# Gated linear attention units: mask and states on VectorE ahead of the gate products, two banks for keys and queries, decay exponentials after the key copy

## The edit

On DVE the four gate operations of unit j leave round j and go into round j + 1, between its second and third state; the scan goes to the end of the round. On PE the queries get bank 4, the keys keep bank 1, and the two gate halves take bank 1 and bank 4 in the other order, with waits to match: `q` no longer waits for `kiT`, while `k` and `q` wait for the gate products of the last unit. On ACT the exponentials `Ei` and `Ed` go from ahead of the squares to behind the key copy, right before the gate's sigmoid. On POOL `dec` is copied a round later, the two writes to yT stand between the `Sb` of the next round, and the weight transfers are issued at the end of a round instead of its start. No operation is added or dropped.

```diff
@@ pool_gla
+        def y(j, v2):
+            n, h, tg = 2 * (16 * b + j) + v2, j // NG, j % NG
+            e.wait_ge(s.d_gg, n + 1)
+            e.wait_ge(s.d_ot, n + 1)
+            e.tensor_tensor(self.yT[:, 2 * h + v2, tg * 512:(tg + 1) * 512], self.tt[v2][:], self.sg[v2][:], op=ALU.mult
+                            ).then_inc(s.q_yg, 1)
...
                     e.tensor_scalar(self.Sb[g % 8], self.state[g % 2], self.dec[jg % 3][:, i:i + 1], 1.0, op0=ALU.mult,
                                     op1=ALU.mult).then_inc(s.q_S, 1)
+                    if j >= 1 and i in (1, 2):
+                        y(j - 1, i - 1)
+            if j % 4 == 0 and j // 4 + 1 < 4:
+                for n in ("qk", "gv", "gg"):
+                    self.wload(e, (n, b, j // 4 + 1))
+            if j == 4:
+                self.owload(e, self.d["odd_out_w"][0:1024, :], 4 + 2 * b)
+        y(15, 0)
+        y(15, 1)
@@ pe_gla
-            if rg > 0:
-                e.wait_ge(s.d_q, rg)
             if r >= 2:
-                e.wait_ge(s.d_gg, 2 * rg - 2)
+
+                e.wait_ge(s.d_gg, 2 * rg - 3)
+            elif r == 1:
+                e.wait_ge(s.d_k, rg)
             self.pe_proj(e, banks[1], w[:, :, 128:256], tg).then_inc(s.p_k, 1)
...
-            e.wait_ge(s.d_k, rg + 1)
-            self.pe_proj(e, banks[1], w[:, :, 0:128], tg).then_inc(s.p_q, 1)
+            if r >= 2:
+                e.wait_ge(s.d_gg, 2 * rg - 2)
...
+            self.pe_proj(e, banks[4], w[:, :, 0:128], tg).then_inc(s.p_q, 1)
...
-            if v2 == 1:
-                e.wait_ge(s.d_q, jg + 2 if j < 15 else jg + 1)
-            if jg > 0:
+            if j < 15:
+
+                e.wait_ge(s.d_k if v2 == 0 else s.d_q, jg + 2)
+            else:
                 e.wait_ge(s.d_gg, 2 * jg - 1 + v2)
-            self.pe_proj(e, banks[4 if v2 == 0 else 1], w[:, :, v2 * 128:(v2 + 1) * 128], tg).then_inc(s.p_gg, 1)
+            self.pe_proj(e, banks[1 if v2 == 0 else 4], w[:, :, v2 * 128:(v2 + 1) * 128], tg).then_inc(s.p_gg, 1)
@@ dve_gla
                 state(j, 0)
                 state(j, 1)
...
+                if j >= 1:
+                    gates(j - 1)
                 state(j, 2)
                 state(j, 3)
...
+        gates(15)
```

More of the change, by code:

```diff
@@ L584, in pool_gla @@
         e.memset(self.rmask.rearrange("p (a b) -> p a b", a=4)[:, :, 0:1], 0.0).then_inc(s.q_rm, 1)
-        for j in range(-2, 16):
-            jg = 16 * b + j
[L587 to L591, removed]
+        def y(j, v2):
[4 more added lines that the diff above has]
+                            ).then_inc(s.q_yg, 1)
+        for j in range(-1, 16):
+            jg = 16 * b + j
+            if j + 1 < 16:
+                rg = jg + 1
+                e.wait_ge(s.a_Ed, rg + 1)
+                if rg >= 3:
+                    e.wait_ge(s.d_S, 4 * (rg - 2) + (1 if j >= 0 else 0))
+                    e.wait_ge(s.q_S, 4 * (rg - 2))
+                e.tensor_copy(self.dec[rg % 3], self.Ed[rg % 2].rearrange("p (a b) -> p a b", a=4)[:, :, 127]
+                              ).then_inc(s.q_dec, 1)
             if j >= 0:
@@ L967, in q @@
             w = block("qk", r)
[L968 to L969 removed]
+            if r >= 2:
+                e.wait_ge(s.d_gg, 2 * rg - 2)
+            elif r == 1:
+                e.wait_ge(s.d_q, rg)
+            elif b == 0:
+                e.wait_ge(s.a_gb, 8)
+            self.pe_proj(e, banks[4], w[:, :, 0:128], tg).then_inc(s.p_q, 1)
         def T(r):
@@ L1380, in gate @@
                 e.wait_ge(s.q_yg, n - 1)
-            e.activation(sg[:], banks[4 if v2 == 0 else 1][:, :], AF.Exp, scale=-1.0).then_inc(s.a_gs, 1)
+            e.activation(sg[:], banks[1 if v2 == 0 else 4][:, :], AF.Exp, scale=-1.0).then_inc(s.a_gs, 1)
             e.wait_ge(s.a_gs, 2 * n + 1)
@@ L1424, in act_gla @@
                              ).then_inc(s.a_kt, 1)
+            if j + 2 < 16:
+                rg = jg + 2
+                e.wait_ge(s.d_B, rg + 1)
+                if rg >= 2:
+                    e.wait_ge(s.d_k, rg - 1)
+                    e.wait_ge(s.d_q, rg - 1)
+                    e.wait_ge(s.q_dec, rg - 1)
+                e.activation(self.Ei[rg % 2], self.Bc, AF.Exp, scale=1.0 / 16).then_inc(s.a_Ei, 1)
+                e.activation(self.Ed[rg % 2], self.Bc, AF.Exp, scale=-1.0 / 16).then_inc(s.a_Ed, 1)
             if j >= 0:
@@ L1728, in state, with gates @@
                 e.scalar_tensor_tensor(new, old, d, U, op0=ALU.mult, op1=ALU.add).then_inc(s.d_S, 1)
+        def gates(j):
+            jg, h = 16 * b + j, j // NG
+            for v2 in range(2):
+                n = 2 * jg + v2
+                sg, tt = self.sg[v2], self.tt[v2]
+                e.wait_ge(s.a_gg, n + 1)
+                e.tensor_tensor(sg[:], banks[1 if v2 == 0 else 4][:, :], sg[:], op=ALU.mult).then_inc(s.d_gg, 1)
+                e.wait_ge(s.a_rsb, jg + 1)
+                if n >= 2:
+                    e.wait_ge(s.q_yg, n - 1)
+                e.scalar_tensor_tensor(tt[:], banks[6 + v2][:, :], self.vcols[:, 2 * h + v2, 6:7], self.rsb,
+                                       op0=ALU.mult, op1=ALU.mult).then_inc(s.d_ot, 1)
         for j in range(-2, 16):
@@ L1759, in dve_gla @@
                     e.wait_ge(s.p_O, rg - 1)
-                e.scalar_tensor_tensor(self.qdT[rg % 2], banks[1][:, :], QS, self.Ed[rg % 2], op0=ALU.mult, op1=ALU.mult
+                e.scalar_tensor_tensor(self.qdT[rg % 2], banks[4][:, :], QS, self.Ed[rg % 2], op0=ALU.mult, op1=ALU.mult
                                        ).then_inc(s.d_q, 1)
[L1762 to L1773, removed]
+            if j + 2 < 16:
+                rg = jg + 2
+                e.wait_ge(s.a_sp, rg + 1)
+                if rg > 0:
+                    e.wait_ge(s.a_Ed, rg)
+                e.tensor_tensor_scan(self.Bc, self.rmask, self.sp, 0.0, op0=ALU.mult, op1=ALU.add).then_inc(s.d_B, 1)
+        gates(15)
     def dve_sb(self, e, b):
```

18 lines of the change are left out of this document (removed).

## The computation

```
log_a = log_sigmoid(glr @ gate_w + gate_b) / 16
bcum  = cumsum(log_a) within a chunk
q_dec = q * dk**-0.5 * exp(bcum)
k_inv = k * exp(-bcum)
att   = tril(q_dec @ k_inv.T)
o     = att @ v + q_dec @ state
state = exp(b_last) * state + k_end.T @ v
yc    = rmsnorm(o) * silu(gate)        # gate = h @ odd_in_w[:, 5136:6160]
```

## Where the time went without the edit

| | |
|---|---|
| time, median of 3 runs | 3276.97 us (3274.13 to 3278.36) |
| profiled execution, its own time | 3279.62 us |
| its span on the slowest core (core 7) | 3277.8 us |
| PE busy | 2711.6 us, 83% of the span |
| DVE, ACT, POOL busy | 1710.3, 1492.4, 1166.5 us |
| chain that ended last | PE 58%, DMA 11%, DVE 10%, issue 9%, ACT 9% |
| span of the cores | 3250.3 to 3277.8 us, granted clock 0.925 to 0.935 |

### One profiled run, no edit

The page is one execution under the profiler, slowest core; times in us unless marked ns, Lnnn a source line. Parts: engine busy times, 40 slices in busy tenths (PEclk is TensorE's granted clock), DMA queues, the critical chain, the costliest instruction groups (busy, mean ns, idle before and its releaser), DMA issues.

```text
span 3277.8 us, 61994 instructions; the slowest of 8 cores (3250.3 to 3277.8 us)
## 1 busy us (share of the span) xinstructions
PE 2711.6 (83%) x18256; PEld 1532.4 (47%) x18256; DVE 1710.3 (52%) x2257; ACT 1492.4 (46%) x3167; POOL 1166.5 (36%) x1010
## 2 busy tenths in 40 slices
PE   5698769798968988777889999966877788999997
PEld 3443444443354444444355665533444435566553
DVE  0356532555642263333566767755333365776777
ACT  1531231432032244444157777754444416777773
POOL 2333003224102312322146766621233215766760
PEclk9699999899999988888989999987888899999999
DMA  9844521561813272310624112054231061312105
GB/s 157 159 65 75 195 40 26 166 174 21 200 71 52 37 240 59 46 20 1 166 47 53 15 15 27 21 155 141 52 46 20 1 199 18 49 15 26 16 2 205
DMA packets 224839, 253.69 MB, mean 77 GB/s; under 512 B 91129, under 2 KB 175097, under 8 KB 224528
## 3 DMA queue, kind: packets, MB, share of 16 engines
q0 software_dynamic: 176928, 80.26, 20.0%
q1 hardware_dynamic: 47602, 169.48, 15.2%
HBM read 262.85 MB, written 67.11 MB: 101 GB/s over the span
## 4 chain that ended last, share of the span: by engine, by line
PE 58%; DMA 11%; DVE 10%; issue 9%; ACT 9%; POOL 2%; DVEq 0%; SPq 0%; ACTq 0%; POOLq 0%
PE bank L747 18%; PE bank L1111 10%; PE bank L894 5%; PE bank L1097 4%; PE bank L1128 4%; PE bank L818 4%; PE bank L1158 3%; PE bank L1143 3%; DMA arena<-x 2%; DMA wr<-ada_w 2%; PE bank L952 2%; DMA arena<-xs_scratch 2%; DVE arena L1792 2%; DMA xs_scratch<-xt 2%; PE bank L736 1%
## 5 line engine op out<-in xcount | busy, mean ns | idle before, releaser
L747 PE MATMUL bank<-hT,wr 128*128 128x512 bf16 x3072 | 756.1, 405 | 54.2 <-DVE arena L1755 43.6
L1792 DVE TENSOR_TENSOR_SCAN arena<-arena,bank 128x2048 f32<-128x2048 f32 (+15 forms) x256 | 614.4, 2412 | 264.2 <-ACT arena L1462 264.0
L747 PEld LDWEIGHTS bank<-hT,wr 128*128 128x128 bf16 x3072 | 308.8, 102 | 465.9 <-issue 157.0
L894 PE MATMUL bank<-ow,yT 128*128 128x512 bf16 x2048 | 481.0, 394 | 17.7 <-DVE tt L1676 17.4
L646 POOL TENSOR_TENSOR xt<-arena 128x1536 bf16<-128x1536 f32 (+15 forms) x171 | 341.9, 2001 | 222.6 <-PE bank L1143 116.9
L1111 PE MATMUL bank<-hT,wr 128*128 128x512 bf16 x1536 | 392.1, 381 | 30.2 <-ACT tt L1499 22.2
L1462 ACT ACTIVATE arena<-bank 128x512 f32<-128x512 f32 (+3 forms) x640 | 347.0, 544 | 104.0 <-PE bank L1128 82.1
L894 PEld LDWEIGHTS bank<-ow,yT 128*128 128x128 bf16 x2048 | 205.9, 102 | 276.2 <-issue 67.8
L1128 PE MATMUL bank<-arena 128*128 128x512 bf16 (+3 forms) x640 | 226.6, 356 | 29.1 <-ACT arena L1462 13.4
L1471 ACT ACTIVATE junk<-bank 128x512 bf16<-128x512 f32 (+3 forms) x426 | 231.0, 549 | 27.0 <-PE bank L1143 26.0
L617 POOL TENSOR_TENSOR yT<-tt,sg 128x512 bf16<-128x512 f32 x64 | 81.1, 1267 | 444.7 <-DVE tt L1772 444.7
(11 more groups left out here) (166 smaller groups left out, 4251.0 us busy)
## 6 DMA issues: line engine op xcount, KB each, us to landing
arena<-xs_scratch SPq DMA_DIRECT2D x80, 512.0 KB, 5.6
arena<-x SPq DMA_DIRECT2D x48, 512.0 KB, 7.0
xs_scratch<-xt SPq DMA_DIRECT2D x48, 512.0 KB, 5.9
xs_scratch<-arena SPq DMA_DIRECT2D x48, 512.0 KB, 5.5
xt<-xs_scratch SPq DMA_DIRECT2D x48, 512.0 KB, 5.5
wr<-even_in_w POOLq DMA_DIRECT2D x40, 512.0 KB, 7.7
wr<-odd_in_w POOLq DMA_DIRECT2D x80, 256.0 KB, 5.2
wr<-ada_w POOLq DMA_DIRECT2D x24, 512.0 KB, 17.8
```

The lines of the kernel that those rows point to most:

```text
L747: mm = e.matmul(pb[:, :], w[:, kc, :], self.hT[:, kc, tg * 512:(tg + 1) * 512], start=(kc == 0), stop=(kc == 7))
L894: mm = e.matmul(self.banks[obanks[n % nb]][:, :], self.yT[:, j, i * 128:(i + 1) * 128], self.ow[:, j, dh * 512:(dh + 1) * 512], start=(j = ...
L1792: e.tensor_tensor_scan(row, row, bass.AP(one.tensor, one.offset, [[512, 128], [0, L]]), 1.0, op0=ALU.mult, op1=ALU.mult).then_inc(s.d_P, 1)
```

## On the chip

The kernel now needs 5.8% less time.

| | before | after |
|---|---|---|
| time, median | 3277.66 us (3274.13 to 3280.12) | 3086.12 us (3080.34 to 3091.39) |
| ratio, 95% interval | | 0.9416 (0.9392 to 0.9440) |
| profiled execution, its own time | 3279.62 us | 3091.39 us |
| its slowest core | core 7, 3277.8 us | core 1, 3089.6 us |
| PE busy | 2711.6 us, 83% | 2632.5 us, 85% |

The kernel is 191.5 us faster; 3086 us had been forecast.

A forecast was written before the change was run, and what follows sets the result against it. PE lost time in waits and clock. Rounds 611.0 - 30 x 14.18 = 185.6 us plus tails 5.4 gave 191.0, from profiled 3279.6 to 3088.6; the median, 2.65 lower, 3086. Own range 3066 to 3101, up to 3126 with two rivals.

The forecast's parts named there:

- The walk: One round laid out anew on all engines, from time 0 at the start of the scores: 14.18 us a round.
- the scan's 1.6: VectorE's scan at the end of the round: done at 9.83, `Ei` due at 11.42, so 1.6 us to spare.
- The spares: Slack ahead of PE's waits: `U` 1.3 us, keys 0.9 us, the least; queries 4.44 against 5.71, `O` 6.12 against 7.44.
- One wait: PE ahead of `la`, for ScalarE's norm factor: 0.54 us a round, with `la` going from 0.83 to 0.99.
- The first and the last round of an attention: Start-up and the shorter first and last rounds: left at nothing, said to hold 0 to 4 us.
- The tails: End of each attention: third `Sb` ready at 6.1 instead of last `O` starting at 8.8, 2.7 us earlier, twice 5.4.
- POOL was not stretched: Rival: POOL's work between the products stretched 2.8 times, `O` 1.3 us late 30 times, 3125 us; chance 5%.
- The clock did not fall to 0.88 in the denser stage: Rival: PE's denser stage keeps its mean clock of 0.88, 1.3 us more a round, 3125 us; chance 3%.
- ahead of `la` nothing dropped it: Rival: the wait ahead of `la` holds PE at 1.2 GHz, 6.9 us more a round than before, 3484 us; chance 3%.
- The 13/16 of the Trainium skill: Rival: a current limit holds the whole die at 13/16 clock, 2.6 us more a round, 3164 us; chance 3%.
- The wait did not move to the keys: Rival: PE's keys wait for a late first gate product, so no gain, 3277 us; chance 3%.
- the two named at the start: PE's clock levels in the prediction: the lower level of 1.2 GHz, and 2.4 GHz without the long waits.

## Afterwards

### Why the prediction was right

**The walk held to about 0.1 us.** From the start of the scores, predicted and measured in the round above: mask 0.54 and 0.56; first gate product 2.25 and 2.28; `U` 3.76 and 3.67; second gate product 3.60 and 3.54; `kiT` 6.03 and 6.02; third `Sb` at its end, without the hop, 5.97 and 5.92; `O` 7.44 and 7.34; next scores 14.18 and 14.09. Only behind `kiT` it was further off: `qdT` 7.76 and 8.11, scan 8.37 and 8.72, which left 1.2 us of the scan's 1.6 and cost nothing; why `qdT` was late no run here shows. The spares were therefore real: in this round nothing on PE waited for the states, the gate products, `kiT` or `Sb`. Three of them were tested by using them up: one bank takes the queries' spare, the gate products last take `U`'s, the scan in the middle the keys', and each time the wait appeared at the place that the walk gives.

**One wait was sized too large.** I had taken the spacing of 0.54 us for all three steps from the key copy to the gate's Exp; they are 0.48, 0.52 and 0.52. So the Exp starts at -1.78 instead of -1.84, 0.06 us late and not 0.16, `la` at 0.89 instead of 0.99, and the round is 14.09, not 14.18. The wait of 0.54 was counted from the end of `U(j, 0)`'s two steps at 0.44 us; counted so it is now 0.45. The 0.28 of the profile starts later, at the end of the matmul, as the 0.22 of before did; the prediction set its 0.54 beside that 0.22, and like for like it was 0.38 beside 0.22. The first and the last round of an attention, which I left at nothing, are 13.65 and 13.35 us. Together the rounds give 191.4 us for the 185.6 predicted.

**The tails were right.** The last `O` starts 6.17 us behind its scores (6.1 predicted, 8.8 before): 5.3 us for 5.4.

**Two small things went the other way.** On core 7, where I had measured, the span fell from 3277.8 to 3083.4, 194.4 us against 191.4 + 5.3 = 196.7, so 2.3 us were lost elsewhere. And the slowest core is now core 1, 6.2 us behind core 7; it had lost less before, 300.0 and 303.9 us between first and last scores, and so had less to gain. The sum of the two profiled executions: 191.0 predicted, + 5.8 for the rounds, - 0.1, - 2.3, - 6.2, is the 188.2 measured. The closeness of the total owes something to errors that cancel, and that the median comes within a microsecond of the forecast is luck, since the three runs behind it lie 11 us apart; the mechanism owes nothing to either.

**The rivals.** POOL was not stretched: its third `Sb` takes 0.48 us and its write 1.28. The clock did not fall to 0.88 in the denser stage, it rose to 1.00, and ahead of `la` nothing dropped it. The 13/16 of the Trainium skill ("TensorE: Matmul & The Clock Gate", "Seeing it yourself") does not show in this profile either: with all eight cores in this stage at nearly the same time and PE busy for 98% of it, the granted clock of the rounds is 1.00. The wait did not move to the keys; the scan in the middle shows what it would have cost if it had.

A repeat of the changed kernel (ratio 0.9435) does show a level beside the two named at the start. On cores 4 and 5 the granted clock did not rise above 0.81, which is 13/16, from some 1140 to some 1299 us, and so not in the first 36 us or so of the rounds. Here are the same stretch of core 5 and of core 6, on the same die, and from it eight matmuls of a gate half on core 5, which take 1.89 us else:

```profile
1274.00:1298.00 24.00, 24.00 (x146) 13.93 (x144) 9.28 (x14) 14.72 (x27) 5.85 (x10) 0.81 0.61 67
1274.00:1298.00 24.00, 23.77 (x174) 14.98 (x173) 12.44 (x20) 13.39 (x25) 10.27 (x16) 1.00 0.56 67
```

```profile
1293.61 2.27 PE L750 MATMUL bank<-hT,wr 128*128 128x512 bf16 x8
```

The first attention took these two cores 216.9 and 216.4 us between first and last scores instead of 210.0. So this rival is real on this chip, at 6 to 7 us in that execution; it held two cores of a die, not the whole die of the prediction's sentence, and it ended while the same dense rounds went on.

POOL's new order was not put back by itself. Three rounds with long waits for `kiT` took 23.5 to 24.5 us before (round 4 of both attentions, round 8 of the second), some 12 us over the others together. The two kernels with the old order and idle matmuls still have such rounds; every kernel with the new order has rounds 4 and 8 in line with the others, with the shared bank at 15.6 us or less. That points at POOL's weight transfers, as the prediction has it, but no run shows it alone.

### What to carry to other kernels

When one engine stands still, look at the order of the list that releases it before the length of its entries: here gate products that PE did not need yet, with their own waits for ScalarE, held a mask and two states up for 4.7 us. Walk one round with every engine's times and write down the spare of each new wait; the smallest spare says where the next wait will appear, and a move is only free as long as the waits behind it keep theirs (the scan needed the exponentials to move, and cost 69 us ahead of the gate products and nothing behind them). Waits of some 3 us on PE cost twice here, once themselves and, in many rounds, once more in the clock behind them, and the two are told apart by PE's busy time over the same count of matmuls.

### What was not expected of the hardware

How surely a wait drops PE's clock depends on more than its length. On the core of each profile, over both attentions, the wait of 2.87 us ahead of `U(j, 1)` was followed by slow keys in 26 of 28 rounds of before, with another wait of 1.08 us behind them and rounds of 20.4 us; the two others had the same waits. The same 2.87 us alone, in rounds of 17 to 19 us, was followed by a lower clock in 15 of 28 rounds, and a wait of 2.82 us a little later in the round in 2 of 26, the first with this wait in each attention. With the short wait filled in the old order it was 20 of 28. The cores of one execution differ as much: with the gate products last it was 4 of 28 on core 6 and 19 of 28 on core 1. No run here tells what separates these rounds.
